# Attention steps issued in groups of two units instead of one by one

**Profile.** One profiled execution on the slowest core, in us unless ns is written; L12 is line 12 of the kernel. 1 busy time (PEld: TensorE's weight loads), 2 busy tenths in 40 slices (PEclk: granted clock), 3 DMA queues, 4 the chain that ended last, 5 costly groups with the idle time before them and its releaser, 6 DMA issues.

```text
span 1001.0 us, 12099 instructions
## 1 busy us (share of the span) xinstructions
PE 970.7 (97%) x4818; PEld 592.5 (59%) x4818; DVE 381.4 (38%) x785; ACT 305.2 (30%) x536; POOL 133.7 (13%) x137
## 2 busy tenths in 40 slices
PE   8999999999999999999999999999998988999996
PEld 7776787676788888886444444444443443443475
DVE  4344896655453535417311111110111110113776
ACT  6444434746432223333111111111111111211555
POOL 0320124926600000000000100000000000001000
PEclk9999999999999999999999999999999999999998
DMA  9512220000082250856999999999999999999902
GB/s 333 181 49 78 84 85 8 2 1 1 2 290 88 84 177 34 325 221 242 406 384 423 421 421 421 421 420 420 421 421 422 419 422 421 416 421 399 363 1 85
DMA packets 59145, 256.05 MB, mean 256 GB/s; under 512 B 12222, under 2 KB 12862, under 8 KB 34000
## 3 DMA queue, kind: packets, MB, share of 16 engines
q1 hardware_dynamic: 50224, 248.26, 62.2%
q0 software_dynamic: 2560, 4.20, 1.1%
q10 hardware_dynamic: 6304, 2.80, 1.0%
HBM read 248.95 MB, written 10.49 MB: 259 GB/s over the span
## 4 chain that ended last, share of the span: by engine, by line
PE 81%; DMA 12%; DVE 2%; POOL 2%; ACT 2%; issue 0%; SPq 0%; DVEq 0%
PE psum L749 37%; PE psum L1119 17%; DMA slot<-in_w_up 12%; PE psum L1075 5%; PE psum L1139 4%; PE psum L1140 4%; PE psum L1095 1%; PE psum L1159 1%; PE psum L1261 1%; PE psum L1085 1%; PE psum L964 1%; PE psum L949 1%; PE psum L937 1%; PE psum L925 1%; POOL raw L2211 1%; PE psum L737 1%
## 5 line engine op out<-in xcount | busy, mean ns | idle before, releaser
L1119 PE MATMUL psum<-slot,xt 128*64 128x512 f32 x512 | 232.7, 597 | 11.4 <-DMA slot<-in_w_up 10.8
L1120 PE MATMUL psum<-slot,xt 128*64 128x512 f32 x512 | 232.9, 597 | 0.0
L1119 PEld LDWEIGHTS psum<-slot,xt 128*64 128x64 f32 x512 | 65.7, 136 | 133.2 <-issue 128.9
L1140 PE MATMUL psum<-slot,ht 128*64 128x512 f32 x256 | 115.9, 595 | 0.0
L1139 PE MATMUL psum<-slot,ht 128*64 128x512 f32 x256 | 115.9, 595 | 0.0
L749 PE MATMUL psum<-w_hi,act_hi 128*128 128x512 f32 x288 | 115.4, 401 | 0.3 <-DVE act_lo L1655 0.3
L2227 POOL DMA_INDIRECT pair_rows<-y,slot_pair x30 | 30.4, 1014 | 619.4 <-ACT y L1500 619.4
L749 PE MATMUL psum<-w_lo,act_hi 128*128 128x512 f32 x288 | 112.5, 391 | 0.0
L749 PE MATMUL psum<-w_hi,act_lo 128*128 128x512 f32 x288 | 112.1, 389 | 0.0
L574 DVE TENSOR_TENSOR w_lo<-raw,w_hi 128x2048 fp32r<-128x2048 f32 (+1 forms) x30 | 68.8, 2294 | 83.7 <-ACT w_hi L569 83.6
L1493 ACT ACTIVATE small<-psum,slot_inv 64x512 f32<-64x512 f32 x32 | 21.9, 685 | 251.5 <-PE psum L1120 250.5
(11 more groups left out here) (294 smaller groups left out, 1491.4 us busy)
## 6 DMA issues: line engine op xcount, KB each, us to landing
slot<-in_w_gate SPq DMA_DIRECT2D x64, 1024.0 KB, 24.1
slot<-in_w_up SPq DMA_DIRECT2D x64, 1024.0 KB, 21.3
slot<-in_w_down SPq DMA_DIRECT2D x64, 1024.0 KB, 21.7
raw<-in_w_in SPq DMA_DIRECT2D x21, 1024.0 KB, 5.0
raw<-in_w_out SPq DMA_DIRECT2D x4, 1024.0 KB, 5.4
pair_in<-pair_rows SPq DMA_DIRECT2D x4, 1024.0 KB, 14.3
slot<-in_w_ple_gate SPq DMA_DIRECT2D x4, 1024.0 KB, 12.0
rows_tok<-in_x SPq DMA_DIRECT2D x8, 256.0 KB, 5.4
```

The lines of the kernel that those rows point to most:

```text
L1119: mm_g = pe.matmul(ps[FIRST:2 * FIRST, :], left, g[:, k, :], start=first, stop=last)
L1120: mm_u = pe.matmul(ps[0:FIRST, :], left, u[:, k, :], start=first, stop=last)
L1140: mm = pe.matmul(ps[FIRST:2 * FIRST, :], left, w[:, k, 512:1024], start=first, stop=last)
```

**Old kernel.**

| what | us |
| --- | --- |
| median of 3 runs (lowest, highest) | 1001.12 (999.84, 1001.39) |
| the profiled execution | 1002.85 |
| its span, first to last instruction | 1001.0 |
| attention of branch a: first S after the products of va to the last P | 38.2 |
| attention of branch b: the same up to the gate product | 31.5 |

**Computes.**

```python
logits = einsum('bqhd,bqkhd->bqhk', q_c, k_sel) * scale     # scores
logits = where(ok, logits, -inf)
probs  = softmax(logits, axis=-1)
o      = einsum('bqhk,bqkhd->bqhd', probs, v_sel)           # product with v
```

**Change tried.** The list of attention steps is written in groups of two units: two S, one T, two P, one T. For odd u from 3 on a group is S(u) S(u+1) T(u-3) P(u-5) P(u-4) T(u-2); units below 0 and above 15 are left out. What is left at the end is P12 T14 P13 T15 P14 P15, with the transposes of branch a in four pairs between them. The arithmetic is the same. DVE's reciprocals of units 3 to 14 move with it: they come in twos, those of u-2 and u-1 behind the maxima of unit u, for odd u from 5 on; the number of exponents that they wait for is adapted.

```diff
 def attention_steps(branch, between=()):
 
-    out, between = [], list(between)
-    for u in range(LAG, NU + LAG + 1):
-        if u < NU:
-            out.append(("scores", branch, u))
-        if u < NU + LAG:
-            out.append(("turn_p", branch, u - LAG))
-        if u > LAG:
-            out.append(("pv", branch, u - LAG - 1))
-        if u >= NU - 1:
-            out += between[:2]
-            between = between[2:]
-    assert not between
-    return out
+    step = lambda kind, *units: [(kind, branch, u) for u in units]
+    pairs = [list(between[n:n + 2]) for n in range(0, 8, 2)]
+    out = []
+    for u in range(LAG, NU, 2):
+        out += step("scores", *range(u, min(u + 2, NU))) + step("turn_p", u - LAG)
+        out += step("pv", *[v for v in (u - LAG - 2, u - LAG - 1) if v >= 0]) + step("turn_p", u - LAG + 1)
+    out += pairs[0] + step("pv", NU - 4) + step("turn_p", NU - 2) + pairs[1] + step("pv", NU - 3)
+    return out + step("turn_p", NU - 1) + pairs[2] + step("pv", NU - 2) + pairs[3] + step("pv", NU - 1)
...
-                if i:
+                if 0 < i <= LAG:
+                    invert_sums(a, i - 1)
+                elif i > LAG and i % 2:
+                    invert_sums(a, i - 2)
                     invert_sums(a, i - 1)
...
         def invert_sums(branch, i):
 
             u = NU * BR[branch] + i
-            dve.wait_ge(exp_done, 2 * u + 2)
+            dve.wait_ge(exp_done, 2 * u + 2 + (LAG <= i < NU - 1 and i % 2))
             dve.reciprocal(rs[:, u % len(prob)], rs[:, u % len(prob)]).then_inc(sum_inverted, 1)
```

**Forecast.** POOL was taken to set attention's pace up to T12, PE after it. Pauses of 0.60 us plus P10's 0.65 made 1.25 a branch, +2.5 us for two: 1003.6 us from the median 1001.12, range 1001.0 to 1005.4.

**Effect.** New time over old: 1.0034, so close to no change.

| | median us | lowest, highest | profiled execution | its span |
| --- | --- | --- | --- | --- |
| before, 6 runs | 1001.56 | 999.84, 1002.01 | 1002.85 | 1001.0 |
| changed, 6 runs | 1004.98 | 1004.40, 1005.63 | 1004.40 | 1002.6 |

The ratio is 1.0034, 95% interval 1.0023 to 1.0046: slower by 2.3 to 4.6 us. The forecast was 2.5 us, which made 1003.6 from the median of 1001.12 that was known then. Timed again later in eight runs beside 31 of the kernel before it is 1.0027 (1.0015 to 1.0039), 1004.59 against 1002.01.

What follows compares the result with a forecast made beforehand.

Steps and rivals of the forecast that it cites:

- The start: Start of each branch: unit 3's reciprocal comes later, so POOL gets a new pause of 1.07 us ahead of unit 3.
- the first step: Start of the chain: S4 needs S2's banks, drained by DVE at 173.34; PE starts 0.06 us later, at 173.40.
- The middle: POOL's pauses ahead of units 7 and 11: two of 0.30 us, 0.60 a branch, replace the old 1.07.
- P10: End of each branch: P10, formerly ahead of T12 in time on POOL's pace, now stands behind it, costing +0.65 us.
- The price of T to S: PE's change from T to S products: between nothing and 0.205 us, put at 0.15 like its neighbours.
- One to one: Behind attention the chain stays on PE, so what attention gains or loses should reach the end in full.
- rival 1: Changes of kind decide: PE is the bound and keeps its 4.6 us saving, 996.5 us; chance 4%.
- Rival 2: Not slower: unit 3's reciprocal arrives by 177.12, POOL never pauses, -0.4 us a branch, 1000.3 us; chance 12%.
- Rival 3: Slower still: T3, T7, T11 wait for DVE's copies of T2, T6, T10; +3 us, 1006.6 us; chance 12%.
- Up to T12 the pace is POOL's: In attention up to T12, POOL sets the pace: 8.5 us for four units and 1.07 us of pauses.
- This saving can't reach the end: PE's saving, 0.7 us in four units and 4.6 us in both branches, brings nothing before T12.

Runs made afterwards that it cites:

- undoing the first group: Against the changed kernel, start order S3 T0 S4 T1 as before, unit 3's reciprocal behind unit 4's maxima; 1001.81 us, ratio to the kernel before 1.0007.
- 2.6 us of pure delay: Against the kernel before, 24 more transposes on PE ahead of the product of gate_b's second half; 1004.14 against 1001.76 us, ratio 1.0026.
- light POOL: POOL scales only the first 128 columns of each head; ratio to the kernel before 0.9998 in the old order, 1.0000 in the changed kernel.
- the order with two more of them in each branch: Against the changed kernel, start order S3 T0 S4 T1 as before, all else grouped; 1001.81 us, ratio to the kernel before 1.0007.
- the share: DVE instead of POOL scales head 1 of each width-4 unit; ratio 1.0001 on the kernel before, 1.0000 in groups with start undone and P10 ahead of T12.
- the later remainder: `ot_lo` of P3, P7 behind the next unit's maxima on DVE, in groups with start undone and P10 ahead of T12; 1000.16 us, ratio to before 0.9982.

**Why the prediction was right, and where not.**

**The sum.** The forecast was +2.5; measured were +2.54 and +2.62 in the stretch, +3.4 and +2.6 in the two series of runs. The terms came out one by one. The start was put at +1.07 for each branch; the pause measures 1.13 in the trace, and undoing the first group gave back 2.12 for both branches. Most of the 0.06 between them is the first step: PE's start 0.06 us after DVE's last pass on S2's banks stood on no row, and the changed kernel takes 0.14 (173.49 to 173.63). The middle was put at 0.60 in place of 1.07 and measures that. P10 was put at +0.65 for each branch, and moving it gave back 1.30 for both. The price of T to S was put at 0.15 by its neighbours, because the trace of before was said not to show it. It does, once in a branch: from T0 to S4 are 1.02 us (172.63 to 173.65), 0.88 of it the products, so 0.14. In the changed kernel T5 to S9 takes 0.37 us (185.19 to 185.56), 0.22 of it the products, so 0.15.

**The way to the end.** One to one was claimed from the chain; 2.6 us of pure delay came out as 2.4. That the first six runs showed 3.4 stays without a cause beyond their chance. Of the thirteen comparisons in the table one does not fit: the changed kernel with the light POOL is 1.66 us shorter in the stretch, and its time is the same, within -1.0 to +0.9 us. No run asked why; one in thirteen outside a 95% interval may be chance.

**Rivals.** The changes of kind do not decide (rival 1): the order with two more of them in each branch was 2.1 us faster. They are worth something once POOL and the start are out of the way: 3.0 us, an estimate from the stretches less PE's waits. So far the rule of the Trainium skill ("TensorEngine Tiling (Array Packing)", Key Properties: changing the tiling mode drains TensorE) agrees with the runs; it did not decide the time. Rival 2 fell at the place that was named for it, ACT's exponent ahead of T0's copy. Rival 3 was right about the place, T7 and T11 stand 0.29 us for DVE's copies as the sum had it, and these stayed below what POOL has in hand; one more pass on DVE, the share or the later remainder, brought it out.

**What was wrong.** "Up to T12 the pace is POOL's" does not hold in the middle of the old order. A POOL with little more than half the work left the period from T6 to T10 at 9.14 us; `ot_lo` moved on DVE alone, with the whole scaling on POOL, brought it to 8.77. So it was the queue behind `ot_lo` that set this period, and POOL's 8.5 us and PE's 8.5 us both had some 0.6 us of slack in it. The prediction named this queue, rightly, as the cause of POOL's pauses in the earlier trace rows, and counted the pauses to POOL's pace. It did not see that the same queue holds PE too, by way of ACT's exponent and the copy behind it. "This saving can't reach the end" held: PE's 8.5 us were not the bound, and in the groups POOL is the next one, with its 8.5 us and a pause of 0.30 in the 8.80 us from T6 to T10 (186.63 to 195.43); with the light POOL these are 8.31. The sum did not hang on the wrong reading: its terms are what POOL gets later in the new order, where it does hold PE, 0.17 to 0.82 us at T4, T8 and T12. The reading did mislead the experiments: light POOL in the old order was expected to give 2.8 us and gave 0.67.

**What to carry to other kernels.**

A reordering that saves one engine a known price has to be followed through every in-order list that it passes: here S4, moved ahead of T0 on PE, put an exponent ahead of a copy on ACT and held back a reciprocal on DVE, and that one place cost more than the grouping could show. When several engines lie within a few per cent of one another's load, the saving is worth only the distance to the next one; count what each needs for a period before pricing it. And where the engine that the chain runs through pauses in a steady period, its work is not what sets that period: look at what ends the pause, and at which other engines the same queue holds back.

**What the runs showed that was not expected.**

The two score products of a unit contract over different halves of the array's rows and write different banks, and they run beside each other. S4 of the kernel before is two instructions for each head; those of the two heads start together, 0.01 us apart, and the second pair follows 0.53 us later. The transposes on the full array start one by one, 0.109 us apart. PE's timeline in two windows of 0.1 us, at the start of T0 and at the start of S4:

```profile
172.63 0.33 PE L949 MATMUL psum<-cst,small 128*128 128x128 f32 x1
...
173.65 0.70 PE L937 MATMUL psum<-kt,qt 64*128 64x512 f32 x2
```

So the 0.215 us for each unit of width are two pairs, one behind the other, at 0.107 us for 128 columns, about what one transpose takes. And two remainders moved on DVE's list alone, with PE's order untouched, took 1.16 us from the stretch of the kernel before, about as much as all that the groups could be made to give.
